# A hybrid decoder block on eight cores: the split ring of the output and MLP weights goes from four halves to eight

## The chip, the cores and the metric

The kernel is one program on all 8 NeuronCores of one Trainium2 chip; no core talks to another. The time is the device time of the slowest core, in microseconds (us). The kernel before takes 762.9 us (median of 2 runs, 762.03 to 763.76).

## The reference

One layer, one batch of 512 tokens, width 2048, float32. In short:

```python
h = rmsnorm(x, g_attn)
proj = h @ w_in                      # q, k, v of 16 heads of 128: 6 "A", 4 "B", 6 "C"
out_a = dilated_attention(qa, ka, va, table_a)       # three (window, dilation) patterns, merged
out_b = diff_attention(qb, kb, vb, table_b, ...)     # two softmax maps, their difference, a norm per head
out_c = stick_breaking_attention(qc, kc, vc)
x = x + concat(out_a, out_b, out_c) @ w_out          # 2048 x 2048
h = rmsnorm(x, g_mlp)
x = x + square(relu(h @ w_mlp_in)) @ w_mlp_out       # 2048 x 8192 and 8192 x 2048
return rmsnorm(x, g_final)
```

## The kernel before, in words

Each core owns 64 of the 512 tokens (every eighth one) and reads all weights. Keys and values are never formed for all tokens: queries are carried through the key weights (`carry`, stage one), scored against x (`add_scores`), the probabilities weigh x (`weigh`), and the weighted x is projected by the value weights (`project`). After the attention come the output projection (`wo`, 16 units), the residual and its norm, and the MLP in 16 chunks of 512 hidden columns: `up` of chunk c (4 units), then `down` of chunk c-1 (4 units); the list `MLP` (L433) has 32 entries, up 0, up 1, down 0, up 2, down 1 and so on to down 15. Its index is n; each entry has 8 halves, h = 0 to 7.

**A unit** is 1 MB of weights, 128 partitions x 2048 float32, loaded by one DMA from SP (L480). There are 212 units. They go into 12 slots: 8 of `raw` and 4 of `work` (`extra`). SP issues the load of a unit when the unit that held its slot has been split (`slot_free`, L451: `sp.wait_ge(s_lo, SPLIT_OF[old])`), in the fixed order of `LOAD_ORDER`. So the DMA can be at most 12 units ahead of the splits.

**A split** turns a half of a unit (128 x 1024) into two float32r parts, hi and lo: ScalarE copies the half to the hi part (L527), VectorE subtracts it from the half and writes the lo part (L835). TensorE then multiplies both parts (`both_parts`, four matmuls for a half). The parts lie in a ring of four places, `w_parts` (`SPLIT_RING`, 8 KB of each partition for a place), or for the halves of x in a ring of two, `x_parts`. ScalarE may write a place only when TensorE has multiplied the half that it held (`parts_of`, L368, and the wait at L526). 

**The order of the work** is written out by hand for each engine, and each engine executes its instructions in that order. On ScalarE and VectorE, `split(count)` does the next `count` halves of `ORDER` at that point. After the last weighing, the two of them do `out_halves(1)` (the last of the attention's output), 4 splits, `mixed_hi/lo(1)`, 4 splits, the norm of the B heads, 2 splits, `b_mixed`, 16 splits. Then come four rounds b = 0 to 3 that add the residual: wait until TensorE has multiplied `wo` unit 12 + b, ScalarE copies the high rows (L767), VectorE adds the low rows (L1083), from b = 2 on `x1_by_g`, `x1_hi` and `x1_lo` of a quarter, and 2 splits. TensorE turns each quarter (`turn_x1`) once both have been written, and stands between halves of `wo` while it waits for that. Two reductions of the squares (L1097) end the stage, and TensorE's sum of them stands behind half 3 of up 0.

In the MLP one split stands at each (n, h), from n = 0, h = 4 on (L795, L1119), so with what was split before, the half that is split at (n, h) is the half that TensorE uses at (n, h). Beside the splits stand `copy_up` (n, h = 3; it waits until TensorE has ended the up entry n - 1), TensorE's `turn_hidden` (h = 4), `relu_up` on ScalarE (next entry, h = 1), and `hidden_parts` on VectorE (next entry, h = 2). The down entry that uses these waits for them at its first half.

At the end `add_final(g)` on VectorE adds quarter g of the result when down unit 60 + g has been multiplied, `final_sum(g)` on TensorE adds the two row halves (L1501), and ScalarE squares, VectorE scales by g_final, and four stores follow.

## Time and profile before

| | |
|---|---|
| median of the runs | 762.9 us |
| the profiled execution | 765.52 us |
| its span, slowest core (core 5) | 763.8 us |
| spans of the eight cores | 751.0 to 763.8 us |
| TensorE, matmul busy | 651.2 us (85%) |
| TensorE, weight loads busy | 502.3 us (66%) |
| VectorE busy | 584.1 us (76%) |
| ScalarE busy | 515.2 us (67%) |
| moved by DMA | 227.70 MB, mean 298 GB/s |

The shares are averages over stages with different limits, so they don't tell what bounds a stage. The profile's line of DMA in 40 slices shows 8 and 9 tenths in the first tenth of the time, 4 to 9 in the middle, and 9 from about 400 us to the end of the weights. In the chain of work that ended last, 40% of the span is DMA, 38% TensorE, 12% VectorE and 7% ScalarE.

### The profile page before, as it was taken

To read this page: it belongs to the slowest core of one execution; us is meant where nothing else is said; L and a number is where in the kernel's file an instruction comes from. 1 tells how busy PE (TensorE), PEld (TensorE's weight loads), DVE (VectorE), ACT (ScalarE), POOL (GpSimd) and SP (SyncE) were. 2 spreads that over 40 slices of the span, in tenths; PEclk is the share of its full clock that TensorE was granted. 3 is DMA by queue.
4 is the path that set the end of the run, shared out by engine and by line. 5 is a ranking of instruction groups with operands and counts; after the bars stand their busy time and mean duration, and the time that the engine had idled before them with its cause. 6 is when DMAs were issued, how large, how long until landed. Compare 5 with 4: busy or idle time off the path is not lost.

```text
span 763.8 us, 9051 instructions; the slowest of 8 cores (751.0 to 763.8 us)
## 1 busy us (share of the span) xinstructions
PE 651.2 (85%) x3362; PEld 502.3 (66%) x3362; DVE 584.1 (76%) x645; ACT 515.2 (67%) x640; POOL 4.9 (1%) x13
## 2 busy tenths in 40 slices
PE   4788899999999999969777999987777778777775
PEld 1577789999989989946565666655444445444442
DVE  3676754666738798879798999987777777778785
ACT  4766544445548787668677999866676766667664
POOL 0000000000000000000000000000000000000000
PEclk9999999999979999998989999999999999999998
DMA  8999699856876678889989999999999999999991
GB/s 266 341 341 314 225 273 327 313 186 221 273 258 219 226 269 274 280 274 294 336 279 343 345 345 346 327 343 344 346 336 337 344 347 342 330 346 342 348 291 32
DMA packets 32683, 227.70 MB, mean 298 GB/s; under 512 B 3728, under 2 KB 3856, under 8 KB 5440
## 3 DMA queue, kind: packets, MB, share of 16 engines
q1 hardware_dynamic: 31648, 225.10, 87.1%
q10 hardware_dynamic: 992, 2.03, 1.1%
q8 instruction: 27, 0.44, 0.3%
q14 instruction: 16, 0.13, 0.1%
HBM read 226.53 MB, written 0.58 MB: 297 GB/s over the span
## 4 chain that ended last, share of the span: by engine, by line
DMA 40%; PE 38%; DVE 12%; ACT 7%; issue 2%; SPq 0%; ACTq 0%; DVEq 0%
PE bank L1153 38%; DMA raw<-w_down 17%; DMA raw<-w_up 9%; DMA work<-w_down 9%; DVE w_parts L835 8%; ACT w_parts L527 4%; DMA raw<-wqac 3%; DMA raw<-wqb 2%; ACT x_parts L527 1%; DVE work L856 1%; ACT work L562 1%; DVE work L1097 0%; DVE x_parts L835 0%; PE bank L1253 0%; DVE carried_ring L1018 0%
## 5 line engine op out<-in xcount | busy, mean ns | idle before, releaser
L835 DVE TENSOR_TENSOR w_parts<-raw,w_parts 128x1024 fp32r<-128x1024 f32 x250 | 296.6, 1220 | 62.3 <-ACT w_parts L527 61.6
L527 ACT ACTIVATE w_parts<-raw 128x1024 fp32r<-128x1024 f32 x250 | 253.5, 1052 | 78.9 <-DMA raw<-w_down 27.3
L1153 PE MATMUL bank<-w_parts,own_stationary 128*128 128x512 f32 x768 | 227.3, 433 | 53.5 <-DVE w_parts L835 52.6
L1153 PEld LDWEIGHTS bank<-w_parts,own_stationary 128*128 128x128 f32 x768 | 140.3, 199 | 133.0 <-DVE w_parts L835 104.5
L1153 PE MATMUL bank<-w_parts,hidden 128*128 128x512 f32 x512 | 147.8, 422 | 30.7 <-DVE w_parts L835 27.5
L1153 PEld LDWEIGHTS bank<-w_parts,hidden 128*128 128x128 f32 x512 | 89.0, 191 | 84.0 <-DVE w_parts L835 70.0
L835 DVE TENSOR_TENSOR w_parts<-work,w_parts 128x1024 fp32r<-128x1024 f32 x102 | 120.5, 1219 | 21.7 <-ACT w_parts L527 21.6
L527 ACT ACTIVATE w_parts<-work 128x1024 fp32r<-128x1024 f32 x102 | 103.9, 1052 | 32.0 <-DMA work<-w_down 15.8
L1153 PE MATMUL bank<-carried_ring,x_parts 128*128 128x384 f32 (+6 forms) x576 | 92.1, 311 | 1.5 <-DVE carried_ring L841 1.5
L1153 PEld LDWEIGHTS bank<-carried_ring,x_parts 128*128 128x128 f32 x576 | 87.2, 196 | 5.0 <-issue 1.6
L534 ACT ACTIVATE carried_ring<-bank,small 128x384 fp32r<-128x384 f32 (+1 forms) x48 | 29.4, 615 | 73.9 <-PE bank L1153 73.8
L841 DVE SCALAR_TENSOR_TENSOR carried_ring<-bank,small,carried_ring 128x384 fp32r<-128x384 f32 (+1 forms) x48 | 31.5, 659 | 51.1 <-ACT carried_ring L534 50.9
L1153 PE MATMUL bank<-probs_hi,x_parts 128*128 128x512 f32 (+3 forms) x256 | 62.4, 317 | 2.7 <-issue 1.6
L1153 PEld LDWEIGHTS bank<-probs_hi,x_parts 128*128 128x128 f32 x256 | 45.5, 188 | 6.0 <-issue 1.9
L1153 PE MATMUL bank<-q_of_a_and_c,raw 128*128 128x64 f32 x352 | 46.0, 282 | 0.0
L835 DVE TENSOR_TENSOR x_parts<-raw,x_parts 128x1024 fp32r<-128x1024 f32 x30 | 36.7, 1223 | 10.4 <-ACT x_parts L527 10.1
L1153 PEld LDWEIGHTS bank<-q_of_a_and_c,raw 128*128 128x128 f32 x352 | 43.2, 198 | 0.0
L1153 PE MATMUL bank<-probs_lo,x_parts 128*128 128x512 f32 (+3 forms) x128 | 41.3, 323 | 0.0
L1153 PE MATMUL bank<-w_parts,carried_ring 128*128 128x256 f32 x256 | 36.8, 287 | 0.8 <-DVE work L991 0.8
L714 ACT ACTIVATE carried_ring<-bank,small 128x512 fp32r<-128x512 f32 x32 | 22.0, 687 | 17.4 <-PE bank L1153 17.3
L1153 PEld LDWEIGHTS bank<-w_parts,carried_ring 128*128 128x128 f32 x256 | 32.3, 189 | 0.9 <-issue 0.9
L527 ACT ACTIVATE x_parts<-raw 128x1024 fp32r<-128x1024 f32 x30 | 31.6, 1052 | 0.0
(157 smaller groups left out, 398.2 us busy)
## 6 DMA issues: line engine op xcount, KB each, us to landing
raw<-w_up SPq DMA_DIRECT2D x43, 1024.0 KB, 33.3
raw<-w_down SPq DMA_DIRECT2D x42, 1024.0 KB, 32.6
work<-w_down SPq DMA_DIRECT2D x22, 1024.0 KB, 32.4
work<-w_up SPq DMA_DIRECT2D x21, 1024.0 KB, 31.6
raw<-wk SPq DMA_DIRECT2D x15, 1024.0 KB, 14.5
raw<-wv SPq DMA_DIRECT2D x13, 1024.0 KB, 5.0
raw<-wqac SPq DMA_DIRECT2D x12, 1024.0 KB, 17.1
raw<-wo SPq DMA_DIRECT2D x11, 1024.0 KB, 7.0
```

Source lines behind the costliest of these rows:

```text
L527: nc.scalar.activation(parts[:, 0, :], raw_half(half), ACT.Copy).then_inc(s_hi, 1)
L534: nc.scalar.activation(carried[:, r % CARRIED_RING, 0, 0:width(r)], bank[4 + r % 2][:, 0:width(r)], ACT.Copy, scale=ga[:, r % NK:r % NK + ...
L562: nc.scalar.activation(sq_new if j else sq_sum, raw_half(ORDER[n]), ACT.Square).then_inc(s_xsq, 1)
L714: nc.scalar.activation(weighted[:, n % Y_RING, :, 0, :], by_query(bank[Y_BANK[n % Y_RING]][:, :]), ACT.Copy, scale=ga[:, n % NK:n % NK + 1 ...
L835: nc.vector.tensor_tensor(parts[:, 1, :], src, parts[:, 0, :].bitcast(F32), ALU.subtract)\
L841: nc.vector.scalar_tensor_tensor(lo, bank[4 + r % 2][:, 0:width(r)], ga[:, r % NK:r % NK + 1], hi.bitcast(F32), ALU.mult, ALU.subtract).th ...
L856: nc.vector.tensor_tensor(sq_sum, sq_sum, sq_new, ALU.add).then_inc(s_sqsum, 1)
L1153: return nc.tensor.matmul(o, a, b, start=start, stop=True, skip_group_check=True)
```

## The change

Three things. **The ring**: from the first half of `wo` on, the parts lie in a ring of eight places: the four of `w_parts`, the two of `x_parts`, and the first 2048 columns of `probs_hi` and of `probs_lo`. The first four halves of `wo` go to the four old places by the old rule; the next four to the new places, once all weighing has been done (the last half of x multiplied), and each later half waits for the half eight before it. **The lead**: after `out_halves(1)` 8 halves are split instead of 4, and everything behind that is unchanged, so from there on the splits stand four halves further than before at each point of the order; at the fourth MLP entry (n = 3) the splits at h = 0 to 3 are left out, on both engines, and from n = 3, h = 4 on each split stands where it stood. **The last unit** (down 63) is loaded by two DMAs of half the columns, each with a semaphore of its own, and ScalarE waits for each half by itself. `final_sum(1)` on TensorE stands behind half 5 of the last entry instead of half 6.

```diff
--- before.py
+++ after.py
@@ -63,7 +63,8 @@
 
 B_BACK_COL = (0, 256, 0, 128)
 RAW_RING, EXTRA = 8, 4
-SPLIT_RING = 4
+SPLIT_RING, LATE_RING = 4, 8
+LEAD_GIVEN_UP = 3
 Y_RING = 3
 Y_BANK = (1, 3, 0)
 X1_BANK = (4, 5, 6, 4)
@@ -345,6 +346,7 @@
         s_mroot, s_mrstd = sem("mlp_root"), sem("mlp_rstd")
         s_upc, s_ht = sem("up_rows_copied"), sem("hidden_transposed")
         s_relu, s_rsq, s_hh, s_hid = sem("relu_made"), sem("relu_squared"), sem("hidden_hi"), sem("hidden_lo")
+        s_last = [sem("first_half_of_last_unit_loaded"), sem("second_half_of_last_unit_loaded")]
         s_gfin = sem("g_final_loaded")
         s_fin, s_fint, s_fsq = sem("final_halves_read"), sem("final_in_psum"), sem("final_squares")
         s_fsum, s_froot, s_frec = sem("final_sum"), sem("final_root"), sem("final_rstd")
@@ -372,7 +374,15 @@
                 x = X_NUM[half]
                 return x_parts[:, x % 2, :, :], X_ORDER[x - 2] if x >= 2 else None
             w = W_NUM[half]
-            return w_parts[:, w % SPLIT_RING, :, :], W_ORDER[w - SPLIT_RING] if w >= SPLIT_RING else None
+            late = w - W_NUM["wo", 0, 0]
+            if late < SPLIT_RING:
+                return w_parts[:, w % SPLIT_RING, :, :], W_ORDER[w - SPLIT_RING] if w >= SPLIT_RING else None
+
+            place = (w_parts[:, 0, :, :], w_parts[:, 1, :, :], w_parts[:, 2, :, :], w_parts[:, 3, :, :],
+                     x_parts[:, 0, :, :], x_parts[:, 1, :, :], *probs_parts)[late % LATE_RING]
+            return place, W_ORDER[w - LATE_RING] if late >= LATE_RING else ("xk", NK // 2 - 1, 1)
+
+        probs_parts = [t[:, 0:2048].rearrange("p (t c) -> p t c", t=2) for t in (p_hi, p_lo)]
 
         def softmax_lo(t):
 
@@ -476,6 +486,12 @@
                     for part in range(2):
                         cols = slice(1024 * part, 1024 * part + 1024)
                         sp.dma_start(raw_of(0)[:, cols], wqb[0][:, cols]).then_inc(s_first[part], 16)
+                    continue
+                if u == len(UNITS) - 1:
+
+                    for part in range(2):
+                        cols = slice(1024 * part, 1024 * part + 1024)
+                        sp.dma_start(raw_of(u)[:, cols], w_down[i][:, cols]).then_inc(s_last[part], 16)
                     continue
                 sp.dma_start(raw_of(u), SOURCE[kind][i % 4 if kind in ("xt", "xk") else i])\
                     .then_inc(s_raw[SLOT[u]], 16)
@@ -519,6 +535,8 @@
                     u = UNIT[unit_of(half)]
                     if u == 0:
                         act.wait_ge(s_first[h], 16)
+                    elif u == len(UNITS) - 1:
+                        act.wait_ge(s_last[h], 16)
                     else:
                         act.wait_ge(s_raw[SLOT[u]], 16 * LOADS[u])
                     parts, replaced = parts_of(half)
@@ -745,7 +763,7 @@
                 if n == NK + 8:
                     b_mixed_hi(0)
             out_halves(1)
-            split(4)
+            split(8)
             mixed_hi(1)
             split(4)
             b_norm_root(1)
@@ -792,7 +810,7 @@
                 copied = MLP[n - 1][1] if n > 0 and MLP[n - 1][0] == "up" else None
                 turned = MLP[n - 2][1] if n > 1 and MLP[n - 2][0] == "up" else None
                 for h in range(8):
-                    if (n > 0 or h >= 4) and done[0] < len(ORDER):
+                    if (n > 0 or h >= 4) and not (n == LEAD_GIVEN_UP and h < 4) and done[0] < len(ORDER):
                         split(1)
                     if n == 0 and h == 5:
                         act.wait_ge(s_x1ss, 1)
@@ -1056,7 +1074,7 @@
                 if n == NK + 8:
                     b_mixed_lo(0)
             add_out_halves(1)
-            split(4)
+            split(8)
             mixed_lo(1)
             split(4)
             b_norm(1)
@@ -1116,7 +1134,7 @@
                 copied = MLP[n - 1][1] if n > 0 and MLP[n - 1][0] == "up" else None
                 turned = MLP[n - 2][1] if n > 1 and MLP[n - 2][0] == "up" else None
                 for h in range(8):
-                    if (n > 0 or h >= 4) and done[0] < len(ORDER):
+                    if (n > 0 or h >= 4) and not (n == LEAD_GIVEN_UP and h < 4) and done[0] < len(ORDER):
                         split(1)
                     if n == 0 and h == 6:
                         dve.wait_ge(s_mroot, 1)
@@ -1491,8 +1509,8 @@
                         mm(bank[6][:, 0:2], x1g[:, 0:P], ones[:, 0:2], True).then_inc(s_x1ss, 1)
                     if h == 4 and copied is not None:
                         turn_hidden(copied)
-                    if n == len(MLP) - 1 and h in (4, 6):
-                        final_sum((h - 4) // 2)
+                    if n == len(MLP) - 1 and h in (4, 5):
+                        final_sum(h - 4)
             final_sum(2)
             final_sum(3)
 
```

## Rows read from the trace of the kernel before

**Rows 1.** Page, part 4: the chain that ended last, by line.

```profile
PE bank L1153 38%; DMA raw<-w_down 17%; DMA raw<-w_up 9%; DMA work<-w_down 9%; DVE w_parts L835 8%; ACT w_parts L527 4%; DMA raw<-wqac 3%; DMA raw<-wqb 2%; ACT x_parts L527 1%; DVE work L856 1%; ACT work L562 1%; DVE work L1097 0%; DVE x_parts L835 0%; PE bank L1253 0%; DVE carried_ring L1018 0%
```

**Rows 2.** Core 5 by stretches: busy us of PE, PEld, DVE, ACT, POOL; clock; DMA; GB/s.

```profile
324.00:325.00 1.00, 1.00 (x6) 0.83 (x5) 1.00 (x4) 1.00 (x5) 0.00 (x0) 1.00 0.00 0
327.00:328.00 1.00, 0.68 (x3) 0.59 (x4) 1.00 (x2) 1.00 (x2) 0.00 (x0) 1.00 1.02 426
328.00:386.00 58.00, 45.57 (x187) 32.68 (x185) 49.04 (x52) 39.48 (x52) 0.00 (x0) 0.91 0.92 308
350.00:365.00 15.00, 14.97 (x60) 9.65 (x59) 14.88 (x15) 13.38 (x15) 0.00 (x0) 1.00 0.98 311
387.00:388.00 1.00, 1.00 (x4) 0.81 (x3) 1.00 (x2) 0.80 (x1) 0.00 (x0) 0.50 0.02 8
390.00:745.00 355.00, 293.70 (x1112) 187.50 (x1111) 295.31 (x277) 263.65 (x291) 0.00 (x0) 0.98 0.99 337
420.00:500.00 80.00, 76.20 (x300) 49.60 (x299) 78.60 (x76) 70.46 (x77) 0.00 (x0) 1.00 1.00 341
```

**Rows 3.** SP's unit loads, by line: issued from 387 to 745 us, time to landing.

```profile
L480 SPq DMA_DIRECT2D raw<-w_down x39: 327/2508/5141, 392.6 to 709.6; - x39
L480 SPq DMA_DIRECT2D raw<-w_up x36: 327/328/3324, 389.8 to 688.6; - x36
L480 SPq DMA_DIRECT2D work<-w_down x21: 327/2236/4757, 395.5 to 712.7; - x21
L480 SPq DMA_DIRECT2D work<-w_up x18: 327/328/2681, 387.5 to 679.1; - x18
...
DMA to landing us min/median/max: 5.8/33.0/35.5
```

**Rows 4.** SP in order of time: start, us, what.

```profile
337.90 5.85 SPq L480 DMA_DIRECT2D raw<-w_up  x2
...
373.80 5.78 SPq L480 DMA_DIRECT2D raw<-w_up  x2
387.46 0.33 SPq L480 DMA_DIRECT2D work<-w_up  x1
```

**Rows 5.** VectorE in the output and residual stage, in order of time; brackets: idle before.

```profile
326.05 4.63 DVE L835 TENSOR_TENSOR w_parts<-raw,w_parts 128x1024 fp32r<-128x1024 f32 x4 [0.35 <-ACT w_parts L527]
...
332.73 0.56 DVE L999 TENSOR_TENSOR own_stationary<-bank,own_stationary 128x384 fp32r<-128x384 f32 x1 [2.05 <-ACT work L693]
...
339.79 0.95 DVE L1004 RECIPROCAL work<-work 128x128 f32<-128x128 f32 x1 [1.91 <-ACT work L697]
340.77 0.35 DVE L1008 SCALAR_TENSOR_TENSOR work<-work,small_inputs 128x128 f32<-128x128 f32 x1
...
343.31 0.28 DVE L1013 TENSOR_TENSOR own_stationary<-work,own_stationary 128x128 fp32r<-128x128 f32 x1
...
362.63 0.67 DVE L1083 TENSOR_TENSOR x_own_rows<-x_own_rows,bank 64x512 f32<-64x512 f32 x1
...
381.49 3.68 DVE L1097 TENSOR_REDUCE work<-work 128x64 f32<-128x1024 f32 x2
385.10 2.34 DVE L835 TENSOR_TENSOR w_parts<-work,w_parts 128x1024 fp32r<-128x1024 f32 x2
```

**Rows 6.** TensorE's waits in the residual and at the first down, in order of time.

```profile
374.75 1.55 PE L1153 MATMUL bank<-halves,x_own_rows 128*128 128x64 f32 x8 [4.02 <-DVE x_own_rows L1083]
...
404.94 6.40 PE L1153 MATMUL bank<-w_parts,hidden 128*128 128x512 f32 x20 [3.05 <-DVE hidden L1107]
```

**Rows 7.** The last two units, in order of time.

```profile
747.46 2.07 PE L1153 MATMUL bank<-w_parts,hidden 128*128 128x512 f32 x4 [2.06 <-DVE w_parts L835]
747.56 2.00 ACT L527 ACTIVATE w_parts<-work 128x1024 fp32r<-128x1024 f32 x2 [0.46 <-DMA work<-w_down]
...
749.06 2.35 DVE L835 TENSOR_TENSOR w_parts<-work,w_parts 128x1024 fp32r<-128x1024 f32 x2
...
754.09 1.20 PE L1153 MATMUL bank<-w_parts,hidden 128*128 128x512 f32 x4
```

## The prediction, made before the changed kernel was run

> **What bounds the kernel now.** I read the page's chain first: by line it is TensorE's matmuls 38% and the loads of the MLP weights 35% (17 + 9 + 9) [rows 1]. That says only that two limits share the time, so the stretches came next [rows 2]. From 390 to 745 us the DMA share is 0.99, at 337 GB/s. VectorE is also full in a part of it (78.6 of 80 us from 420 to 500), because it works off units that lie loaded; later it waits for data. Loads of that stretch take a median of 33.0 us from issue to landing [rows 3], which is a queue of nearly all 12 slots. So the end is where the DMA stream ends: whatever the splits do after 390 us, the weights issued from there on take the same time.
>
> That gives a simple account. From 387.46 on, 39 + 36 + 21 + 18 = 114 units are issued [rows 3, 4]; the DMA stands nearly empty from 387 to 388 (share 0.02) [rows 2], takes up again at about 388.8, and the last unit is seen by ScalarE at 747.56 [rows 7]. That is 358.8 us / 114 = 3.15 us for a unit. **What counts is how many units are through when the DMA restarts at 388.8**, and when it restarts. Before it, there is room: the DMA stands still from 324 to 325, and from 328 to 386 it moves 308 GB/s where the full stream moves 341 [rows 2].
>
> **The ring and the lead.** SP issues a load when VectorE has split the unit in its slot, so the issues follow VectorE. In the output stage VectorE does 26 splits between 326.05 and 362.63, 36.6 us. A split costs 4.63 / 4 = 1.157 us, so 30.1 us; the small operations 0.56 + 0.95 + 0.35 + 0.28 = 2.1 us; the rest, 4.4 us, is idle, mostly the 2.05 us ahead of `mixed_lo` and the 1.91 us ahead of the B norm, both of which hang on TensorE [rows 5]. Afterwards it does 30 splits there: 34.7 + 2.1 = 36.8 us. With eight places no split waits for TensorE (it may be 8 halves behind, 9 us), the loaded data are there (the DMA stood still at 324 us, so the slots were full), and `mixed_hi` on ScalarE comes about 1.5 us later, behind four more copies, while VectorE is still splitting until 335.3. So the four extra splits cover the idle time, and the residual add at 362.63 moves by +0.2 us only.
>
> What is issued: by 362.9 SP has issued two units more than before. The DMA can take them. A unit is 1,048.6 KB; from 328 to 386 it moved 308 GB/s x 58 us = 17,864 KB, 17.0 units, and at 341 GB/s it would be 18.9, so 1.9 of the two fit, and the rest goes into the gap up to 388.8. The queue then runs empty as now, and the restart hangs on the same instruction as now: the first unit split after the two reductions (381.49 to 385.10), done at 387.46 [rows 4, 5]. Four rounds of residual and norm stand between, unchanged in number and order, and there TensorE waits 4.02 us for VectorE's add [rows 6], so it is no limit. From the restart on 112 units remain instead of 114: **2 x 3.15 = 6.3 us less, and 0.2 us back for the later add: 6.1 us.**
>
> One rule bears on this. In one slice (327 to 328) the DMA moved 426 GB/s, while the full stretch has 341 [rows 2]; all cores are at the same place, so I take 341 as the limit when idle time is filled. The Trainium skill (HBM Reference, Specifications) says that two cores share a memory domain, with about 358 GB/s for each when both stream and more for one that streams alone; the trace agrees in both rows. By that rule, extra loads of one core would take from its neighbour, which is the second rival.
>
> **The lead given up.** At n = 3 four splits are left out on both engines. By then VectorE is ahead by the four halves plus the waits that the ring of eight takes away. It stops there for `hidden_parts(1)`, which needs TensorE's fourth half of down 0, and down 0 starts only with the first `hidden_parts` (now at 404.94, after 3.05 us of waiting) [rows 6]. I estimate 2 to 3 us of idle VectorE around 410 us. What hides it is the DMA queue: from 387.5 to 410 VectorE frees a unit in about 2.3 us and the DMA takes one in 3.15, so 2 to 3 units (7 us) wait in it. Cost 0. Without this cover it would be 3 us. `copy_up`, `relu_up` and `turn_hidden` are queued behind four splits (4.7 us) more than before until then; the down entries that wait for them have VectorE ahead anyway, and again only the DMA counts.
>
> **The last unit in two, and `final_sum(1)`.** The first half could be copied up to half a unit's time earlier, 1.5 us. But ScalarE starts at 747.56 and VectorE only at 749.06, because it is still at the halves before and at an add; and TensorE, from 747.46 on, works through four halves and its sums at first at the low clock (four matmuls 2.07 us, later 1.20 us) [rows 7]. The tail is bound behind the landing. `final_sum(1)` one half earlier does the same work in another order. One more issue on SP, 0.33 us [rows 4], is hidden by a queue of 33 us. I take 0; the bounds are 1.2 us gained (one split of VectorE off the path) and 0.5 us lost.
>
> **The sum.** 765.5 us (the profiled execution; 1.7 us around its span of 763.8) - 6.1 = 759.4. The median of the runs is 2.6 us below the profiled one, so I forecast 762.9 - 6.1, **756.8 us**. Against the 2% (15 us) that a measurement of this kernel can tell from no change, it is no change.
>
> **The rivals.**
> 1. Forecast: two units through before the restart, 5 to 7.5 us gained. Chance 0.58.
> 2. The idle DMA time cannot all be filled. For: from 350 to 365 the share is 0.98 at only 311 GB/s [rows 2], so a busy DMA is slower in this stage. At 311 over 58 us it would be 17.2 units, 0.2 more than now, and about 1 more in the gap until 388.8: half the gain or less, 0 to 4 us, about 760. Against: from 365 on the same stage has the full stream again. Chance 0.23.
> 3. The landing does bind the tail too, or the earlier slots also shorten the residual stage: 6.3 + 1.2 + up to 1 = 8.5 us, 754.4. Against: [rows 7]. Chance 0.08.
> 4. Slower: the residual stage is delayed by the four splits that now stand ahead of it on VectorE. Place: the add at 362.63. Price: if the 4.4 us of idle are not filled (TensorE at the low clock holds back the ring, or ScalarE's later `mixed_hi` opens the same hole again), the add comes 4.7 us later; TensorE, waiting all that time, falls to the low clock and does four halves at 2.07 instead of 1.20 us, 3.5 us more. The restart comes 8.2 us later, less 6.3 us gained: 764.8. It decides when the delay is over 6.3 us. Against: the idle time hangs on waits for TensorE's turn and sums, which the extra splits outlast. Chance 0.08.
> 5. Nothing: the loads are not issued earlier, 762 to 763. Against: SP waits for splits alone. Chance 0.03.
>
> **The numbers.** The likeliest case is 755.4 to 757.9; with its neighbours 2 and 3, and about 1 us for the few runs of the median, the range is 753.5 to 761.5, which leaves out case 4, case 5 and the weak end of 2. All cases lie within 2% (747.6 to 778.2); I leave 0.02 for faster and 0.03 for slower.
>
> **What would show it.** In the profile after: 8 splits in a row from 326 us; VectorE idle under 1 us up to the add, which stays at 362 to 364; the DMA at 335 GB/s or more from 328 to 386; a DMA gap near 387, as now, with the first unit after it issued within 0.5 us of 387.5, and 112 units from there (113 issues, the last being two); hidden idle of VectorE near 410; ScalarE's last copies 6 us earlier, and the distance from there to the end unchanged at 16 us. It is wrong if the restart moves by more than 1 us, if fewer than two units more are issued before it, or if the DMA share from 390 on falls below 0.98.

## The result and the profile after

The change takes 755.55 us (median of 12 runs, 753.49 to 760.76) against 763.74 us (median of 11 runs) of the kernel before. The ratio is **0.9909, with a 95% interval of 0.9883 to 0.9935**: 6.9 us less, between 5.0 and 8.9 (the two medians are 8.2 us apart; the ratio is what is used here). All ratios compare only executions in which neither half of the chip was in the slower state with a lower granted clock. The forecast was 6.1 us less and 756.8 us. Within 2% it is no change, but the interval lies wholly below 1. The profiled execution took 756.06 us, its span on the slowest core (core 2) is 754.3 us, and the spans of the eight cores are 740.9 to 754.3 us.

First the stretches of core 2 of the kernel after (columns as in [rows 2]):

```profile
328.00:386.00 58.00, 45.90 (x186) 32.80 (x186) 53.41 (x56) 43.43 (x56) 0.00 (x0) 0.91 0.98 329
350.00:365.00 15.00, 10.99 (x40) 6.71 (x40) 15.00 (x15) 13.78 (x16) 0.00 (x0) 0.96 1.00 350
387.00:388.00 1.00, 1.00 (x5) 0.77 (x5) 1.00 (x2) 1.00 (x2) 0.00 (x0) 0.80 0.99 336
390.00:735.00 345.00, 286.19 (x1104) 188.06 (x1102) 288.66 (x271) 256.40 (x287) 0.00 (x0) 0.98 1.00 341
```
```profile
400.00:420.00 20.00, 16.09 (x66) 12.95 (x65) 17.25 (x19) 15.39 (x19) 0.00 (x0) 0.88 1.00 344
386.00:390.00 4.00, 3.45 (x11) 2.84 (x12) 4.00 (x6) 3.03 (x4) 0.00 (x0) 0.70 1.01 354
```

They answer to [rows 2]. From 328 to 386 us the DMA moves 329 GB/s where it moved 308, and the stretch of 311 GB/s between 350 and 365 has become one of 350. Around 387 us, where it stood still (0.02), it is now busy (0.99). VectorE is busy 53.4 of the 58 us instead of 49.0. The two traces are of different cores (5 before, 2 after), but core 2 before had 308 and 304 GB/s in the first two stretches, so it is not the core. As a mean over the eight cores the stretch from 328 to 386 us went from 312 to 335 GB/s. From 390 us on nothing is different: 341 GB/s at a share of 1.00.

SP's issues on core 2, after: the last before the reductions and the first behind them, then by line from 388 us to the end.

```profile
380.57 0.33 SPq L496 DMA_DIRECT2D raw<-w_up  x1
388.79 0.33 SPq L496 DMA_DIRECT2D raw<-w_down  x1
```
```profile
L496 SPq DMA_DIRECT2D raw<-w_down x39: 327/2502/4660, 388.8 to 702.6; - x39
L496 SPq DMA_DIRECT2D raw<-w_up x35: 327/328/2900, 400.2 to 679.6; - x35
L496 SPq DMA_DIRECT2D work<-w_down x20: 327/2521/4507, 391.1 to 699.4; - x20
L496 SPq DMA_DIRECT2D work<-w_up x17: 327/328/2657, 397.9 to 671.0; - x17
...
DMA to landing us min/median/max: 7.0/32.4/34.7
```

From the first issue behind the reductions on, it is 39 + 35 + 20 + 17 = 111 units and the last one in two loads: 112 where [rows 3] had 114. The two units that are missing here were issued before.

VectorE on core 2, after, in order of time:

```profile
325.85 1.42 DVE L1009 TENSOR_TENSOR work<-bank,work 128x256 f32<-128x256 f32 x4
...
332.17 1.22 DVE L853 TENSOR_TENSOR probs_hi<-raw,probs_hi 128x1024 fp32r<-128x1024 f32 x1
333.30 1.22 DVE L853 TENSOR_TENSOR probs_lo<-raw,probs_lo 128x1024 fp32r<-128x1024 f32 x1
...
336.71 0.55 DVE L1017 TENSOR_TENSOR own_stationary<-bank,own_stationary 128x384 fp32r<-128x384 f32 x1
...
341.71 0.95 DVE L1022 RECIPROCAL work<-work 128x128 f32<-128x128 f32 x1
...
363.60 0.67 DVE L1101 TENSOR_TENSOR x_own_rows<-x_own_rows,bank 64x512 f32<-64x512 f32 x1
...
369.87 0.68 DVE L1101 TENSOR_TENSOR x_own_rows<-x_own_rows,bank 64x512 f32<-64x512 f32 x1 [0.46 <-PE bank L1171]
...
378.19 1.23 DVE L853 TENSOR_TENSOR probs_hi<-raw,probs_hi 128x1024 fp32r<-128x1024 f32 x1 [1.84 <-ACT probs_hi L545]
```
```profile
382.81 3.68 DVE L1115 TENSOR_REDUCE work<-work 128x64 f32<-128x1024 f32 x2
386.43 2.34 DVE L853 TENSOR_TENSOR w_parts<-raw,w_parts 128x1024 fp32r<-128x1024 f32 x2
...
404.38 5.50 PE L1171 MATMUL bank<-w_parts,hidden 128*128 128x512 f32 x16 [3.91 <-DVE hidden L1125]
...
407.38 1.23 DVE L853 TENSOR_TENSOR w_parts<-raw,w_parts 128x1024 fp32r<-128x1024 f32 x1 [2.00 <-ACT w_parts L545]
```

The rows with `probs_hi` and `probs_lo` are splits into the new places; at 1.22 us they cost what one into `w_parts` costs [rows 5]. `mixed_lo` at 336.71 and the B norm's reciprocal at 341.71 have no idle time ahead of them, where [rows 5] had 2.05 and 1.91 us (those rows name ScalarE, which itself stood waiting for TensorE ahead of both, 2.59 and 3.33 us).

The tail on core 2, after:

```profile
739.34 1.20 PE L1171 MATMUL bank<-x_parts,hidden 128*128 128x512 f32 x4 [0.54 <-DVE x_parts L853]
...
739.42 1.06 ACT L545 ACTIVATE probs_hi<-work 128x1024 fp32r<-128x1024 f32 x1 [0.51 <-DMA work<-w_down]
...
740.69 1.06 ACT L545 ACTIVATE probs_lo<-work 128x1024 fp32r<-128x1024 f32 x1 [0.21 <-DMA work<-w_down]
740.94 1.22 DVE L853 TENSOR_TENSOR probs_hi<-work,probs_hi 128x1024 fp32r<-128x1024 f32 x1
...
743.62 1.20 PE L1171 MATMUL bank<-probs_hi,hidden 128*128 128x512 f32 x4
```

ScalarE copies the last two halves one by one, at 739.42 and 740.69, as they land; VectorE starts its part 1.4 to 1.5 us after the start of each copy, and TensorE takes each of the last four halves in 1.1 to 1.2 us. From the copy at 740.69 to the end of the span it is 13.6 us.

### The profile page after: what moved, and what is told of

Same layout as the page of the kernel before. It is cut to its first block, busy times and chain, and to the rows that moved or that the text cites. A ratio compares the mean times of both kernels' runs of the same rounds, so it can differ in the third digit from the quotient of the medians.

```text
span 754.3 us, 9052 instructions; the slowest of 8 cores (740.9 to 754.3 us)
## 1 busy us (share of the span) xinstructions
PE 648.8 (86%) x3362; PEld 508.1 (67%) x3362; DVE 583.2 (77%) x645; ACT 512.1 (68%) x640; POOL 4.9 (1%) x13
## 4 chain that ended last, share of the span: by engine, by line
DMA 39%; PE 35%; DVE 18%; ACT 5%; issue 2%; SPq 0%; ACTq 0%; DVEq 0%
PE bank L1171 34%; DMA work<-w_down 13%; DMA raw<-w_down 9%; DMA raw<-w_up 8%; DVE w_parts L853 8%; DMA work<-w_up 4%; DVE x_parts L853 4%; DMA raw<-wqac 3%; DMA raw<-wqb 2%; ACT w_parts L545 2%; DVE probs_hi L853 2%; DVE probs_lo L853 2%; ACT x_parts L545 1%; DVE work L874 1%; ACT probs_hi L545 1%
## 5 line engine op out<-in xcount | busy, mean ns | idle before, releaser
L853 DVE TENSOR_TENSOR w_parts<-raw,w_parts 128x1024 fp32r<-128x1024 f32 x154 | 184.1, 1221 | 36.7 <-ACT w_parts L545 36.7
L545 ACT ACTIVATE w_parts<-raw 128x1024 fp32r<-128x1024 f32 x154 | 156.2, 1052 | 41.5 <-DMA raw<-w_down 15.4
L1171 PE MATMUL bank<-w_parts,own_stationary 128*128 128x512 f32 x448 | 130.3, 426 | 35.0 <-DVE w_parts L853 34.2
L1171 PEld LDWEIGHTS bank<-w_parts,own_stationary 128*128 128x128 f32 x448 | 80.9, 196 | 78.4 <-DVE w_parts L853 58.2
L853 DVE TENSOR_TENSOR x_parts<-raw,x_parts 128x1024 fp32r<-128x1024 f32 x78 | 93.3, 1222 | 18.6 <-ACT x_parts L545 18.3
L1171 PE MATMUL bank<-w_parts,hidden 128*128 128x512 f32 x256 | 75.1, 429 | 20.8 <-DVE w_parts L853 16.9
L545 ACT ACTIVATE x_parts<-raw 128x1024 fp32r<-128x1024 f32 x78 | 79.9, 1052 | 13.8 <-DMA raw<-w_up 9.1
L1171 PEld LDWEIGHTS bank<-w_parts,hidden 128*128 128x128 f32 x256 | 45.7, 196 | 49.7 <-DVE w_parts L853 38.7
L853 DVE TENSOR_TENSOR w_parts<-work,w_parts 128x1024 fp32r<-128x1024 f32 x54 | 64.4, 1221 | 12.9 <-ACT w_parts L545 12.9
L545 ACT ACTIVATE w_parts<-work 128x1024 fp32r<-128x1024 f32 x54 | 54.5, 1051 | 15.4 <-DMA work<-w_down 8.5
L1171 PE MATMUL bank<-x_parts,own_stationary 128*128 128x512 f32 x160 | 48.4, 437 | 2.3 <-DVE x_parts L853 2.3
L1171 PEld LDWEIGHTS bank<-x_parts,own_stationary 128*128 128x128 f32 x160 | 29.4, 201 | 18.2 <-DVE x_parts L853 13.5
## 6 DMA issues: line engine op xcount, KB each, us to landing
raw<-wk SPq DMA_DIRECT2D x15, 1024.0 KB, 13.6
```

Of the source, the lines that this page charges most:

```text
L545: nc.scalar.activation(parts[:, 0, :], raw_half(half), ACT.Copy).then_inc(s_hi, 1)
L853: nc.vector.tensor_tensor(parts[:, 1, :], src, parts[:, 0, :].bitcast(F32), ALU.subtract)\
L1171: return nc.tensor.matmul(o, a, b, start=start, stop=True, skip_group_check=True)
```

## The experiments

The eight cores of one execution reach the end of the attention up to 8 us apart in the profile before and 10 in the one after, and the spread of the runs was 10 to 40 us in the later groups, so most ratios are wide. So beside the ratio I read an **interval** in each profile: from VectorE's add of the last output halves (the marker; L991 in the kernel before, the last thing ahead of the first moved instruction, but for early) to the start of ScalarE's last copy of a weight half, and the **tail** from there to the end. Where a load was split the last copy is a row of its own; where the row holds two copies, the second starts about 0.95 us after it. "Stage" is the DMA rate from 340 to 390 us. **"Left"** is what the DMA had still to move 100 us after the start of that add, in units of 1 MB (1,048.6 KB): all kernels move the same bytes in all, so it counts directly how far the DMA has come, whatever the tail does. 100 us lies 37 to 40 us behind the restart, in the full stream. All are means over the eight cores; "left" scatters by 0.1 to 0.4 from core to core.

| kernel | group | ratio (95%) | interval | tail | stage, GB/s | 500 to 730 us, GB/s | left |
|---|---|---|---|---|---|---|---|
| before | 0 | 1 | 422.1 | 14.0 | 308 | 342 | 104.0 |
| the change | 0 | 0.9909 (0.9883 to 0.9935) | 415.1 | 13.1 | 338 | 340 | 101.9 |
| ring_lead | 1 | 0.980 (0.962 to 0.998) | 419.4 | 14.4 | 333 | 339 | 102.2 |
| tail_only | 1 | 1.009 (0.992 to 1.026) | 426.3 | 14.1 | 305 | 339 | 104.1 |
| ring_only | 1 | 0.991 (0.951 to 1.032) | 427.7 | 14.3 | 308 | 338 | 104.1 |
| lead_kept | 1 | 0.991 (0.957 to 1.025) | 421.7 | 17.9 | 334 | 338 | 102.1 |
| change_again | 2 | 0.9950 (0.9911 to 0.9989) | 421.4 | 14.0 | 333 | 337 | 102.2 |
| early | 2 | 0.988 (0.978 to 0.998) | 417.6 | 13.8 | 335 | 337 | 101.3 |
| lead_two | 2 | none | 422.2 | 14.4 | 329 | 337 | 102.3 |
| before_gap | 2 | 1.0057 (1.0019 to 1.0095) | 429.8 | 14.5 | 309 | 337 | 104.8 |
| before_again | 3 | none | 422.9 | 13.6 | 315 | 341 | 104.1 |
| change_third | 3 | 0.9865 (0.9815 to 0.9914) | 417.4 | 12.5 | 336 | 339 | 102.0 |
| early_again | 3 | 0.987 (0.982 to 0.992) | 413.3 | 13.9 | 337 | 340 | 101.0 |
| change_gap | 3 | 0.9902 (0.9863 to 0.9941) | 418.0 | 13.7 | 333 | 341 | 102.6 |

Kernels of one group ran on the same chip. Intervals are compared inside a group only: the full DMA stream had 342 GB/s in one group and 337 in another, which is 5 us over 350 us. "Left" depends little on that rate and is compared across groups too: the kernels without the lead have 104.0 to 104.1 in three groups (before_gap, which moves something else, 104.8). In several profiles some cores had a lower clock than the others (in lead_kept all eight, 0.93 to 0.95); where it matters it is said. A ratio of "none" is one for which too few executions could be compared.

**Which part gives the gain: ring_lead, tail_only, ring_only (group 1)**

```diff
 ring_lead, against the change
-                if u == len(UNITS) - 1:
-                    ... two loads with s_last, and ScalarE's wait for them (cut)
-                    if n == len(MLP) - 1 and h in (4, 5):
+                    if n == len(MLP) - 1 and h in (4, 6):
```

> The change without its last part: the last unit is one load again and final_sum(1) stands behind half 6. The stream theory (two units more are through the DMA before 388 us, 2 x 3.15 us; the tail of the last unit gives nothing) expects 6 to 7 us under the kernel before, ratio 0.991 to 0.992, and the time from ScalarE's last copy to the end as in the kernel before. The rival that the tail gives a good part (the profile after has a tail about 1 to 2 us shorter) expects 5 us or less under before, ratio 0.9935 or more.

```diff
 tail_only, against the kernel before
+                if u == len(UNITS) - 1:
+                    ... two loads with s_last, and ScalarE's wait for them (cut)
-                    if n == len(MLP) - 1 and h in (4, 6):
+                    if n == len(MLP) - 1 and h in (4, 5):
```

> The kernel before with the last part alone: the last unit as two loads and final_sum(1) behind half 5. The stream theory expects no change (0 to -0.5 us, ratio 0.999 to 1.0) since VectorE and TensorE bind the tail behind the landing; the tail rival expects -1.2 to -2 us (one VectorE split off the path, and TensorE not idle long enough to lose its clock), seen on most of the eight cores as a shorter time from the last copy to the end.

```diff
 ring_only, against ring_lead, on ScalarE and on VectorE
-            split(8)
+            split(4)
-                    if (n > 0 or h >= 4) and not (n == LEAD_GIVEN_UP and h < 4) and done[0] < len(ORDER):
+                    if (n > 0 or h >= 4) and done[0] < len(ORDER):
```

> The ring of eight places without the lead: four halves split after the attention output as before, none left out later, the last unit in one load. If it is the lead that fills VectorE's idle time (the 2.05 and 1.91 us ahead of mixed_lo and the B norm, which the order of the work causes and not the ring), this gives 0 to -1.5 us, because only the short waits of ScalarE for a free place (0.7 us each, four times) go. If the ring alone lets the loads be issued earlier, it gives 5 us or more.

The ratios are too wide to divide the gain. The stage does it: ring and lead have 333 GB/s and an interval of 419.4 us, ring alone 308 GB/s and 427.7, the tail alone 305 GB/s and 426.3, the last two as in a kernel before. What is left 100 us after the marker says the same: 102.2 units with ring and lead, 104.1 with either of the others, 104.0 to 104.1 before. (On the four cores of ring_only and the six of tail_only at the usual clock, the intervals are 429.7 and 426.9.) VectorE in ring_only, core 5, shows why the places alone do nothing:

```profile
318.12 1.42 DVE L1001 TENSOR_TENSOR work<-bank,work 128x256 f32<-128x256 f32 x4
...
326.55 0.56 DVE L1009 TENSOR_TENSOR own_stationary<-bank,own_stationary 128x384 fp32r<-128x384 f32 x1 [2.04 <-ACT work L703]
327.08 1.23 DVE L845 TENSOR_TENSOR probs_hi<-raw,probs_hi 128x1024 fp32r<-128x1024 f32 x1
328.22 1.22 DVE L845 TENSOR_TENSOR probs_lo<-raw,probs_lo 128x1024 fp32r<-128x1024 f32 x1
...
333.62 0.95 DVE L1014 RECIPROCAL work<-work 128x128 f32<-128x128 f32 x1 [1.91 <-ACT work L707]
```

The new places are used, and the two idle times of [rows 5] stand there unchanged, 2.04 and 1.91 us. They come from the order of the work. In ring_only VectorE needs 37.4 us from the add of the output halves to the first residual add on seven of the eight cores, as on most cores of the kernel before (37.4 to 37.5 on five, 38.4 to 38.5 on three). The expectation of ring_only (0 to -1.5 us) can't be checked in the time, with the interval of its ratio. tail_only showed no gain; how the tail part stands, below. The other half of the question was not asked: a lead with the old four places was not run, so no run shows that the lead needs the new places, and how many.

**Does giving the lead up cost or help: lead_kept (group 1)**

```diff
-LEAD_GIVEN_UP = 3
+LEAD_GIVEN_UP = -1
```

> The change with the lead of four halves kept to the end instead of given up at the fourth MLP entry. The stream theory expects the same time as the change within 0.5 us, since the DMA is saturated from 340 us on whatever the order of the splits: giving the lead up is neutral. The rival, that the standstill costs (VectorE idle 2 to 3 us near 410 us) would make this 2 to 3 us faster than the change; and that the lead does harm (copy_up, relu_up and hidden_parts come later, and TensorE waits at each down entry) would make it slower, most in the stretch before 500 us.

The stage is the same, and so is what is left (102.1), but **the tail is 17.9 us on average, where the others have 12.5 to 14.5**. The expectation that the lead does harm through late `hidden_parts` had named the right instruction, but looked for it before 500 us; there nothing shows. Core 3 of lead_kept, at the end (the core with the longest tail, 20.7 us):

```profile
736.48 0.42 ACT L807 ACTIVATE work<-work 128x256 f32<-128x256 f32 x1
...
739.34 0.43 DVE L1125 TENSOR_TENSOR hidden<-work,hidden 128x256 fp32r<-128x256 f32 x1
...
739.91 6.75 PE L1171 MATMUL bank<-w_parts,hidden 128*128 128x512 f32 x16 [5.68 <-DVE hidden L1125]
740.59 1.04 ACT L545 ACTIVATE probs_lo<-work 128x1024 fp32r<-128x1024 f32 x1
```

With the lead kept, ScalarE's `relu_up` and VectorE's `hidden_parts` of the last chunk stand behind four more splits, and at the end a split stands for a unit that has yet to land. TensorE waits 5.68 us for `hidden` and starts the last down entry at 739.91, less than a us before ScalarE copies the last half (740.59); all eight halves come after that, and not two or three as in the change. This stands on every core: in lead_kept TensorE waits 1.7 to 5.7 us for `hidden` ahead of the last down entry, which starts 0.7 to 4.2 us before the last copy, and in the other thirteen traces no core waits as much as 1 us for it there. The low clock of this profile doesn't explain it: from the last copy to the end the granted clock is 0.81 to 0.91, in the change 0.83 to 0.94, and cores of ring_only at the same mean clock of 0.94 to 0.95 have tails of 13.2 to 13.9 us. So giving up the lead is no repair of something near 410 us, it is what lets the last chunk's hidden values pass the last loads. That it is exactly at n = 3 was not tried.

**The change and the kernel before again: change_again (group 2), before_again and change_third (group 3)**

> The change itself, unaltered, beside the others of this group for a direct comparison. Every theory expects what was measured before: ratio near 0.991 to the kernel before, and a DMA rate from 340 to 390 us of 329 GB/s or more on every core.

> The kernel before, unaltered, so that its trace stands beside the others of the same group. Ratio 1.0 within its interval. From the add of the output halves near 324 us (just ahead of the first instruction that the change moves) to the last copy of ScalarE it took 420.9 to 424.2 us on seven cores of the first profile; the stream theory expects the change to be 6 to 7 us shorter in this interval than this run, whatever the rate of the DMA is here.

> The change itself once more. Stream theory: the interval from the add of the output halves to ScalarE's last copy is 6 to 7 us shorter than in before_again, ratio 0.990 to 0.993. Rival (a part of the gain was chance of the first profiles, as the ratio of 0.995 in the group before suggests): 3 to 4 us shorter, ratio 0.995.

The three ratios of the change are 0.9909, 0.9950 and 0.9865; their intervals have only 0.9911 to 0.9914 in common, which is 6.7 us. The first has the narrowest. The interval fell by 7.0 us in group 0 and by 5.5 us in group 3: 6.3 us on average, against the 6.1 forecast. Group 3 came out under the 6 to 7 us of the stream theory in this interval and above it in the ratio (0.9865, where 0.990 to 0.993 was expected). What is left differs by 2.1 units in both groups (104.0 to 101.9, 104.1 to 102.0), which at 3.15 us is 6.7 us.

**Dose: lead_two (group 2)**

```diff
 lead_two, against ring_lead, on ScalarE and on VectorE
-            split(8)
+            split(6)
-                    if (n > 0 or h >= 4) and not (n == LEAD_GIVEN_UP and h < 4) and done[0] < len(ORDER):
+                    if (n > 0 or h >= 4) and not (n == LEAD_GIVEN_UP and h < 2) and done[0] < len(ORDER):
```

> The ring of eight with a lead of two halves (6 splits after the attention output instead of 8, two left out at n = 3), the last unit in one load. If the gain is the number of units brought forward times 3.15 us, this is one unit: half the gain of the full lead, 3 to 3.5 us under the kernel before (ratio 0.9955), a DMA rate from 340 to 390 us about midway between 306 (before) and 337 (change), near 320 to 325 GB/s. If the gain comes from the ring or from the tail, it is either all there or not at all.

No ratio came out of it, and the profile does not follow the expectation: 329 GB/s in the stage instead of 320 to 325, and an interval of 422.2 us against 421.4 of change_again, of which it lacks the tail part. So by the trace one unit brought forward gave nearly as much as two. The account left something out. VectorE reaches the first residual add 35.5 us after the marker, where the kernel before and the change both have 37.8 as a mean over the cores; the reciprocal of the norm comes at 61.2 us (before 63.7, change 63.9). In a row a split takes 1.135 us (2.27 us from 349.98 to 352.25 on core 2 after, for two). Two more of them already make both idle times vanish, 4.3 us of waiting for 2.3 us of work, so the residual stage comes 2 us or more earlier than before; the third and fourth find no idle time left and are paid in full, 2.27 us. So lead_two has one unit more to move from a restart that comes 2.8 us earlier than in the change: 3.15 against 2.8 us. There is no trace of the kernel before in this group, but what is left gives the size: 102.3 units in lead_two, 102.2 in change_again and 104.0 to 104.1 in the kernels before. A lead of two halves gives 1.7 of the 1.8 units that the full lead gives in this group.

**Is the gap at 387 us what costs: before_gap (group 2), change_gap (group 3)**

```diff
 on VectorE only; before_gap against the kernel before, change_gap against ring_lead
+            split(2)
             dve.wait_ge(s_x1sq, 4)
             dve.wait_ge(s_x1l, 4)
             ... the two reductions
-                    if (n > 0 or h >= 4) and ...:
+                    if (n > 0 or h >= 6) and ...:
```

> The kernel before with one move on VectorE: the two splits of up 0, halves 4 and 5, stand ahead of the two reductions (3.68 us) instead of behind them. In the kernel before the DMA stands still around 387 us, waiting for exactly the unit split there. The stream theory says that this gap is lost for good: the first issue after it comes 3.7 us earlier, and the time falls by up to the length of the gap, 1.5 to 2.5 us (ratio 0.997 to 0.998). The rival: the norm and so TensorE come 2.4 us later, and that costs as much as it gives, or 2 us more.

> The move of before_gap (VectorE's next two splits ahead of the two reductions) made on the change, with the last unit in one load. On the kernel before it cost 0.6%: the load came 2.4 us earlier, but then the ring of four was full while TensorE waited for the later reduction, and VectorE stood until TensorE moved. With eight places this second stop should be gone: the stream theory expects no change against the change itself (within 1 us but for the last unit's part), since no DMA gap is left near 387 us to be filled. If it costs 4 us here too, it is the later norm and not the full ring that costs.

before_gap is slower, 0.6% (0.2 to 1.0%), and has 104.8 units left instead of 104.0, so here the stream theory was wrong and its rival right. The DMA on core 1 of before_gap, and what TensorE, ScalarE, VectorE and SP did:

```profile
387.00:390.00 3.00, 0.07 (x1) 0.08 (x1) 2.87 (x2) 0.00 (x0) 0.00 (x0) 0.57 0.97 306
390.00:395.00 5.00, 5.00 (x14) 4.05 (x15) 3.21 (x4) 3.87 (x5) 0.00 (x0) 0.57 0.42 159
395.00:400.00 5.00, 5.00 (x21) 3.41 (x19) 4.98 (x6) 5.00 (x7) 0.00 (x0) 1.00 0.83 275
```
```profile
386.24 3.63 DVE L1098 TENSOR_REDUCE work<-work 128x64 f32<-128x1024 f32 x2
386.35 0.33 SPq L480 DMA_DIRECT2D work<-w_up  x1
...
389.93 0.59 PE L1154 MATMUL bank<-ones,work 128*128 128x2 f32 x2 [6.35 <-DVE work L1098]
...
390.55 0.26 ACT L799 ACTIVATE small<-bank,small 128x1 f32<-128x1 f32 x1 [5.68 <-PE bank L1154]
...
391.79 1.23 DVE L835 TENSOR_TENSOR w_parts<-raw,w_parts 128x1024 fp32r<-128x1024 f32 x1 [1.92 <-ACT w_parts L527]
...
394.24 0.33 SPq L480 DMA_DIRECT2D raw<-w_up  x1
```

The load at 386.35 is earlier, relative to the reductions, as intended. But the next comes only at 394.24, 7.89 us behind it, where the kernel before has 2.33. TensorE waits 6.35 us for the later reductions, and ScalarE, which takes the root of TensorE's sum (L799) right behind these two splits, waits 5.68 us for TensorE and copies no further half before 390.71; so VectorE has 1.92 us idle behind the reductions that it would not have had. The gap of the DMA moved to 390 to 395 (share 0.42) and grew. Moving one issue forward is worth nothing when the issues behind it hang on the same TensorE wait.

In change_gap the same move stands on eight places, and the expectation was that this second stop is gone. It is not. Core 2:

```profile
385.59 3.63 DVE L1108 TENSOR_REDUCE work<-work 128x64 f32<-128x1024 f32 x2
385.70 0.33 SPq L490 DMA_DIRECT2D raw<-w_down  x1
...
389.90 0.26 ACT L809 ACTIVATE small<-bank,small 128x1 f32<-128x1 f32 x1 [5.67 <-PE bank L1164]
...
391.14 1.23 DVE L845 TENSOR_TENSOR w_parts<-work,w_parts 128x1024 fp32r<-128x1024 f32 x1 [1.92 <-ACT w_parts L537]
...
393.59 0.33 SPq L490 DMA_DIRECT2D work<-w_down  x1
```

The same 1.92 us idle, and 7.89 us between the two issues, on all eight cores of both kernels. So the stop is not a full ring, as the expectation had it: TensorE waits behind half 3 of up 0, when two of four places are in use in before_gap and six of eight in change_gap. It is the order on ScalarE. What differs is what the DMA still has queued. As means over the cores, from 65 to 70 us after the marker, before_gap moves 99 GB/s, change_gap 234 and change_third 324. The move seems to cost change_gap something too: 418.0 against 417.4 us in the interval, 102.6 against 102.0 units left (the ratios, 0.9902 and 0.9865, overlap). Change_gap also lacks the tail part. So the move costs it between 0 and 2 us, where before_gap pays 2.4 us by the units left and 4 (1.4 to 7.2) by its ratio, and this is no evidence for the eight places: change_gap differs from before_gap by the lead as well.

**More of the same: early (group 2), early_again (group 3)**

```diff
+EARLY_AT = 21
     in split_order, for the value-weight halves behind weighing n:
-            use("wv", n + 2)
+            for half in range(n + 2 + (n > EARLY_AT), min(n + 3 + (n >= EARLY_AT), WEIGHS)):
+                use("wv", half)
     on ScalarE and VectorE:
-                split(halves_at(n))
+                split(halves_at(n) + (n in (EARLY_AT, WEIGHS - 1)))
-            split(8)
+            split(6)
     the places join the ring one by one: columns 0 to 1023 of both probability
     tensors behind weighing 16, one place of x behind weighing 30, the last two behind 32
```

> A further step on top of the change, to see whether idle DMA time still remains to be filled: one value-weight half more is split from weighing 21 on (it goes to the columns of the probabilities of the first pass, which are free by then), another half at the last weighing into the place of the last but one half of x, and 6 instead of 8 after the attention output, so the total lead is the same from there on. The stream theory: the DMA moves 255 to 300 GB/s between 300 and 326 us and is not full until 330; half a unit to one unit more goes through before 330 us, so 1.5 to 3 us less than the change. The rival that the DMA is at its limit by then gives no change; and that VectorE's two splits delay the weighing (TensorE bound there) gives up to 2.5 us more.

> The further step (one value-weight half and one output half split ahead of time, 6 instead of 8 after the attention output) once more, beside the change in the same group. The group before gave it 0.988 and the change 0.995. If half a unit to one unit more is brought through the DMA, it is 1.5 to 3 us under the change here too, ratio 0.986 to 0.989; if that was noise, the two are within 1 us.

The interval is about 4 us shorter than in the change in both groups (417.6 against 421.4, and 413.3 against 417.4). But it flatters this kernel: two of the splits now stand ahead of the marker, and delay it. The same add for the first half of the heads stands ahead of both changed places; here it is with the marker, in change_again and then in early, both on core 0:

```profile
274.07 1.41 DVE L1009 TENSOR_TENSOR work<-bank,work 128x256 f32<-128x256 f32 x4
...
318.78 1.42 DVE L1009 TENSOR_TENSOR work<-bank,work 128x256 f32<-128x256 f32 x4
```
```profile
281.17 1.41 DVE L1018 TENSOR_TENSOR work<-bank,work 128x256 f32<-128x256 f32 x4
...
326.92 1.41 DVE L1018 TENSOR_TENSOR work<-bank,work 128x256 f32<-128x256 f32 x4
```

From one to the other it is 44.6 to 44.7 us on every core of change_again and change_third, and 45.7 to 45.8 on every core of early and early_again, 1.1 us more. Taken off, 2.8 and 3.0 us are left. The units left (101.3 against 102.2, and 101.0 against 102.0) are, with the same correction, 0.6 fewer, 1.8 to 1.9 us. Both fall into the 1.5 to 3 us that was expected. The first residual add stands 35.0 instead of 37.8 us after the marker, mostly because these two splits stand ahead of it. The times don't settle it: 0.988 against 0.995 in one group, 0.987 against 0.9865 in the other, where the profile has two cores at a low clock with spans of 767 and 768 us. It beats the kernel before in both; that it beats the change is likely by the trace and not shown in the time.

## Why the prediction was right, and where it was not

- **What bounds the kernel** (the DMA stream from 390 us on): confirmed. Its share and rate are the same after, and the kernels of the table with 329 GB/s or more in the stage, and 101.0 to 102.6 units left, are those with the shorter interval in their group. That issues brought forward always pay was too simple, as before_gap shows.
- **The lead fills VectorE's idle time**: confirmed. Eight splits stand in a row, both idle times are gone, and the first residual add is 37.75 us after the marker against 37.46 on the same core before, +0.3 us where +0.2 was forecast. As a mean over the eight cores it is 37.8 in both, since three cores before had 38.4 to 38.5; core 5, from which the forecast was made, went from 38.35 to 37.75. Two small errors stand behind that: in a row a split takes 1.135 and not 1.157 us (the 4.63 us hold the end of the last one), and the idle times between 326.05 and 362.63 add up to 4.7 and not 4.4 us. ring_only shows that the places alone do not fill it; whether the lead needs them was not run.
- **Two units through before the restart**: 112 instead of 114 to be issued, as counted. By bytes it is a little less at that moment and as much soon after: 65 us after the marker 1.7 units fewer are left than before, at 100 us 2.1. The DMA did not reach the 341 GB/s that I set for filled idle time: 329 from 328 to 386 us on core 2, so 18.2 units instead of 18.9 (before, 17.0), and 354 GB/s from 386 to 390 took the rest; the mean over the cores was 335, the least that I had named.
- **"The queue then runs empty as now"**: this step failed. The share from 387 to 388 us is 0.99; as a mean over the cores the DMA moves 321 GB/s from 61 to 65 us after the marker, where it moved 144 before. The margin was small, 0.1 unit of those 1.9, and the stretch was slower than set. The mechanism was right and the size was off: the rest of the two units, which I had let end before the gap, filled the gap completely. The sum did not hang on it. The measured rate also gives no support to the rival of a stage that can't be filled: 350 GB/s from 350 to 365 us, against 311 before. The neighbours' share that I had weighed against it did not show as a limit under 341, and 341 is no limit of a single core either: core 5 after moved 424 GB/s from 380 to 384 us. That the forecast took the 426 GB/s of one slice for what a core does alone was read too freely: it is 1 us, and no view shows what the neighbour did then.
- **The restart within 0.5 us**: met as a mean over the cores, 62.8 us after the marker where it was 62.7 before: +0.16 us, for 0.2 in the forecast. By the clock of the two profiles it came 1.3 us later (388.79 against 387.46), but core 2 also reached the marker 1.6 us later than core 5 had, which no part of the change explains. On core 2 alone it is 62.9 (388.79 - 325.85) where it was 62.3 (386.87 - 324.53). Half of those 0.6 us is the later add. The other half is TensorE: it now waits 4 us for the first residual add, runs at a granted clock of 0.50, the lower of its two levels, from 364 to 368 us, and the adds at b = 2 wait for it (0.46 us at 369.87). That is the start of the slower rival; as a mean over the cores it costs 0.1 us. In the forecast only the rival had it.
- **The lead given up hides behind the queue**: the standstill is there, 2.00 us idle ahead of the split at 407.38 and smaller ones behind it, TensorE waiting for `hidden` up to 404.38, and the DMA is at 1.00 from 400 to 420 us. The kernel before had 1.38 us idle at the same place (ahead of the split at 407.32), so what the giving up adds is smaller than the 2 to 3 us that I estimated. Cost 0, as forecast. What the giving up is for, I had not seen (lead_kept).
- **The tail, 0 us**: the size is not settled. The tail fell from 14.0 to 13.1 us in group 0 and from 13.6 to 12.5 in group 3. In group 0 TensorE has the full clock at the end of core 2 (granted clock 1.00 from 725 to 750 us, 1.20 us for the four matmuls at 739.34 and at 743.62); on core 5 before it was 0.55 from 747 to 750 us, and the four took 2.07 at first [rows 7]. But change_again has 14.0, tail_only 14.1, and ring_lead and change_gap, without the tail part, 14.4 and 13.7. So between 0 and 1 us, inside the bounds of 1.2 gained and 0.5 lost. On core 5 alone, for which I had written "unchanged at 16 us", it is 12.9 us from the last copy, and 15.3 before by the same measure.
- **The sum**: 6.1 us forecast, 6.9 measured (5.0 to 8.9). 0.16 us given back for the restart for the 0.2 forecast, 2.1 units for 2, up to 1 us gained in the tail. The dose (lead_two) shows what the sum left out: it compared the four splits with the idle time as a total, and did not see that the first two take all of it away.

## What to carry to other kernels

Where a late stage is bound by a full stream, look for idle time of that stream in the stages ahead, and for the engine whose work frees its buffers. Fill that engine's waits with work that frees buffers; more places in a ring did nothing here by themselves. But price what is put ahead of a serial chain on the same engine as well: by the trace, two splits of lead gave about as much as four here. Before you call a full ring the cause of a stop, look at what the engine ahead of it waits for: here it was its own order of work. And when work is moved, check that the marker from which you measure does not move with it. And a lead must be given up before the end, where work that depends on computed values would stand behind loads that have yet to land.

## What the runs showed of the hardware that I had not expected

- A split that writes its parts into another tensor costs the same: 1.22 us into `probs_hi`, `probs_lo` and `x_parts`, 1.22 us into `w_parts`.
- The rate of a busy DMA in the stage at 350 to 365 us was 304 to 311 GB/s before (cores 2 and 5) and 350 after (core 2), at shares of 0.98 to 1.00. So the lower rate was no property of the stage, and a full share did not mean the full rate. That it comes from few units in flight fits the times to landing between 310 and 420 us (median 8.7 us before, 11.5 after), but no run tests it.
- The full stream moved 342 GB/s in one group and 337 in another, with the same bytes to load. Over the 350 us of the MLP that is 5 us, nearly the size of the change, which is why intervals are compared inside a group only.
- The last units do not land at the rate of the stream everywhere. On core 5 of ring_only ScalarE copied the last three at 737.8, 742.5 and 746.9 us, 4.4 to 4.7 us apart, where the stream gives 3.1 us for a unit, while the DMA share fell to 0.76 (735 to 740 us) and 0.32 (740 to 745 us); on core 5 of ring_lead it was 732.2, 734.9 and 737.3. That is a scatter of up to 5 us in the interval above, and the reason why it is a mean over cores.
